# Strassen-like down projections: seven products per row pair in a macaron decoder layer on eight cores

### What does this kernel compute?

```python
D_MODEL, BATCH, SEQ, D_FF = 1024, 8, 4096, 2816

def rmsnorm(x, g):
    x32 = x.astype(jnp.float32)
    r = lax.rsqrt(jnp.mean(x32 * x32, axis=-1, keepdims=True) + EPS)
    return (x32 * r * g.astype(jnp.float32)).astype(x.dtype)

def swiglu(h, w1, w3, w2):
    return (jax.nn.silu(h @ w1) * (h @ w3)) @ w2

def reference(x, mem, ...):
    for l in range(DEPTH):
        x = x + 0.5 * swiglu(rmsnorm(x, ffn1_norm[l]), ffn1_w1[l], ffn1_w3[l], ffn1_w2[l])
        x = x + hybrid_mixer(rmsnorm(x, mix_norm[l]), ...)
        x = x + cross_attention(rmsnorm(x, xa_norm[l]), rmsnorm(mem, mem_norm[l]), ...)
        x = x + 0.5 * swiglu(rmsnorm(x, ffn2_norm[l]), ffn2_w1[l], ffn2_w3[l], ffn2_w2[l])
    return rmsnorm(x, final_norm)
```

### What does the change do?

Both down projections use seven products for each pair of output blocks `(i, i + 4)`, inner blocks in pairs `(2k, 2k + 1)` and the two token chunks: 7 x 11 matmuls in place of 8 x 11, per `i` in 0 to 3. VectorE forms four weight combinations of 128x1408 per `i` (`w2_sums`) and four token differences of 128x5632 per block (`token_sums`, `token_sums_2`, `token_sums_4`), the first two of them after the last gates of the block. Products share PSUM banks, and each is added from there to the blocks of x that it serves: 7 additions per `i` or a few more, for 4 before. x is loaded into one of two buffers and added to in place, the differences lie in the other buffer, and x of the next tile's second chunk is loaded once product 6 of the last pair has run. The gated values become f16. The norms move: squares are formed pair by pair in the down projection, both final norms and one first norm of tiles 1 to 3 are finished inside the following up projection, and the mixer's first q projections run four abreast on `hT` as it comes.

The diff, cut to its core:

```diff
-SLOT_ELEMS = 4096
+SLOT_ELEMS = 4224
+W2Q = 1408
...
+A, B, C, D_, E_ = range(5)
+DOWN_BANKS = [(6, 7, 2, 3, 5), (0, 1, 4, 5, 7)]
+NORM_BANK = 3
+STEADY = [(1, A, True, [(0, 0)]), (2, B, True, [(0, 0)]), (6, A, False, [(0, 1)]), (5, C, True, [(1, 1)]),
+          (7, A, False, [(1, 1)]), (3, C, False, [(0, 1)]), (4, A, False, [(1, 0)])]
+FIRST_CHUNK_EARLY = [(1, A, True, [(0, 0)]), (2, B, True, [(0, 0)]), (6, A, False, [(0, 1)]), (4, D_, True, [(1, 0)]),
+                     (7, A, False, [(1, 0), (1, 1)]), (5, C, True, [(1, 1), (0, 1)]), (3, E_, True, [(0, 1)])]
+SUMS_EARLY = [(5, C, True, [(1, 1)]), (1, A, True, [(0, 0)]), (4, D_, True, [(1, 0)]), (6, A, False, [(0, 1)]),
+              (2, B, True, [(0, 0)]), (7, A, False, [(1, 0), (1, 1)]), (3, C, False, [(0, 1)])]
+QUARTER = {1: (0, 0), 2: (0, 1), 6: (0, 2), 7: (1, 0), 4: (1, 1), 3: (1, 2)}
+
+
+def down_plan(t, layer, i):
+
+    if i < 3:
+        return STEADY
+    return SUMS_EARLY if layer == 1 and t + 1 < NT else FIRST_CHUNK_EARLY
...
-    xT = sb("xT", [128, 8, T], F32)
+    xbuf = [sb(f"xbuf{i}", [128, 2, 8, SUB], F32) for i in range(2)]
...
-    gated = ov("gated", 0, [128, NJ, T], BF16)
-    sl_t = [ov(f"sl{i}", (44, 45, 94, 95)[i], [128, SUB], BF16) for i in range(4)]
-    T4 = ov("T4", 90, [128, 4, SUB], F16)
+    gated = ov("gated", 0, [128, NJ, T], F16)
+    sl_t = [ov(f"sl{i}", (44, 45, 62, 63)[i], [128, SUB], F16) for i in range(4)]
...
+    rstdG = over("rstdG", state, 4, [128, SUB], F32)
+    sqM = over("sqM", memT, 0, [128, 8, SUB], BF16)
+    sqraw = ov("sqraw", 46, [128, 2, 2, SUB], BF16)
+    sqacc = ov("sqacc", 50, [128, 2, SUB], BF16)
+    T1d = [over(f"T1d{i}", xbuf[i], 16, [128, 11, SUB], F16) for i in range(2)]
+    T2dx = [over(f"T2dx{i}", xbuf[i], 27, [128, 5, SUB], F16) for i in range(2)]
+    T2dm = over("T2dm", memT, 0, [128, 6, SUB], F16)
...
+    def w2_quarter(t, l, i, n):
+        if n == 5:
+            e, off = SLOT.get(("s2", t, l, i), (0, 0))
+            return slots_h[e][:, off:off + W2Q].rearrange("p (a b) -> p a b", b=128)
+        half, q = QUARTER[n]
+        return slots_h[SLOT.get(("w2", t, l, i + 4 * half), 0)][:, q * W2Q:(q + 1) * W2Q].rearrange("p (a b) -> p a b", b=128)
+
+    def b_block(t, n, k):
+
+        if n in (1, 7):
+            return gated[:, 2 * k, sl(0 if n == 1 else 1)]
+        if n in (2, 3):
+            return gated[:, 2 * k + 1, sl(0 if n == 2 else 1)]
+        if n == 5:
+            return T1d[1 - t % 2][:, k, :]
+        if n == 6:
+            return T2dx[1 - t % 2][:, k, :] if k < 5 else T2dm[:, k - 5, :]
+        return hT[:, k, sl(1)] if k < 8 else T4[:, k - 8, :]
...
         def down_loads(t, l, home):
-            for m in range(8):
-                load(("w2", t, l, m, 0), w2_d[l][m], ("down", t, l, m, 0 if m < 3 else 1), home[m])
-            for m in range(3, 8):
-                SLOT[("w2", t, l, m, 1)] = home[m]
-                AT[(f"slot{home[m]}", "w2", t, l, m, 1)] = AT[(f"slot{home[m]}", "w2", t, l, m, 0)]
-            for m, old in ((2, 7), (1, 6), (0, 5)):
-                load(("w2", t, l, m, 1), w2_d[l][m], ("down", t, l, m, 1), i=home[old])
-            order[:] = [home[4], home[3], home[7], home[6], home[5]]
+            a0, b0, a1, b1, e = home
+            for i, (a, b) in enumerate([(a0, b0), (a1, b1), (a0, b0), (a1, b1)]):
+                if i >= 2:
+                    pool.wait_ge(S["w2sum"], at("w2sum", t, l, i - 2, 4))
+                if i == 1:
+                    SUM_AFTER[("s2", t, l, 0)] = last_reader[a1]
+                    SLOT[("s2", t, l, 0)] = (a1, 2 * W2Q)
+                load(("w2", t, l, i), w2_d[l][i], ("dn", t, l, i, last_of(t, l, i, (1, 2, 6))), a)
+                load(("w2", t, l, i + 4), w2_d[l][i + 4], ("dn", t, l, i, last_of(t, l, i, (7, 4, 3))), b)
+                if i > 0:
+                    SUM_AFTER[("s2", t, l, i)] = last_reader[e]
+                    SLOT[("s2", t, l, i)] = (e, 0)
+                    last_reader[e] = ("dn", t, l, i, 5)
+            pool.wait_ge(S["w2sum"], at("w2sum", t, l, 3, 4))
+            order[:] = [a0, b0, e, a1, b1] if down_plan(t, l, 3) is SUMS_EARLY else [a0, b0, a1, e, b1]
             turn[0] = 0
...
                 load_chunk(2 * t + 2)
+                sp.wait_ge(S["mm"], at("mm", "dn", t, 1, 3, 6))
                 load_chunk(2 * t + 3)
...
-            norms = down_norms(t, l)
-            for s, m in down_order():
-                wv = v3(weights("w2", t, l, m, s), NJ, 128)
-                early, late = (max(at("gated", t, l, j, s_) for j in js for s_ in (0, 1) if s_ <= s)
-                               for js in (range(NJ - 2), range(NJ)))
-                pe.wait_ge(S["gated"], early)
-                b = ring()
-                group(("down", t, l, m, s), b, ("x", f"d{l}", t, m, s),
-                      [(banks[b], wv[:, j, :], gated[:, j, sl(s)], j == 0, j == NJ - 1) for j in range(NJ)],
-                      late={NJ - 2: ("gated", late)})
-                for what, kind_, t_, c_ in norms.get((s, m), []):
-                    if what == "rest":
-                        ones(kind_, t_, c_)
+            down(t, l)
+
+        def down(t, l):
+            for i in range(4):
+                for n, bank, fresh, _ in down_plan(t, l, i):
+                    b = DOWN_BANKS[i % 2][bank]
+                    key = ("dn", t, l, i, n)
+                    late = {}
+                    if i == 0 and n == 1:
+                        pe.wait_ge(S["gated"], at("gated", t, l, NJ - 3, 0))
+                        pe.wait_ge(S["gated"], at("gated", t, l, NJ - 3, 1))
+                        late = {10: [("gated", at("gated", t, l, NJ - 2, 0))]}
+                    if i == 0 and n == 2:
+                        late = {10: [("gated", at("gated", t, l, NJ - 1, s)) for s in range(2)]}
+                    if n in (1, 2):
+                        weights("w2", t, l, i)
+                    elif n == 4:
+                        weights("w2", t, l, i + 4)
+                        pe.wait_ge(S["dsum"], at("dsum", t, l, 4, 11))
+                    else:
+                        pe.wait_ge(S["w2sum"], at("w2sum", t, l, i, {5: 1, 7: 2, 6: 3, 3: 4}[n]))
+                        if n != 3:
+                            pe.wait_ge(S["dsum"], at("dsum", t, l, {5: 1, 7: 3, 6: 2}[n], 11))
+                    wv = w2_quarter(t, l, i, n)
+                    group(key, b, ("x", "update", t, l, i, n),
+                          [(banks[b], wv[:, k, :], b_block(t, n, k), fresh and k == 0, k == 10) for k in range(11)],
+                          adds=not fresh, late=late)
+                    if i == 3 and n == 5 and down_plan(t, l, 3) is FIRST_CHUNK_EARLY:
+                        ones("mix" if l == 0 else "fin", t, 0, NORM_BANK)
...
+        def w2_sums(t, l, i):
+            v = {n: w2_quarter(t, l, i, n) for n in range(1, 8)}
+            for half in range(2):
+                a = SLOT.get(("w2", t, l, i + 4 * half), 0)
+                dve.wait_ge(S[f"slot{a}"], at(f"slot{a}", "w2", t, l, i + 4 * half))
+            if SUM_AFTER.get(("s2", t, l, i)) is not None:
+                dve.wait_ge(S["mm"], at("mm", *SUM_AFTER[("s2", t, l, i)]))
+            if i == 1:
+                dve.wait_ge(S["mm"], at("mm", "dn", t, l, 0, 5))
+            dve.tensor_tensor(out=v[5], in0=v[7], in1=v[4], op=ALU.add).then_inc(S["w2sum"], tick("w2sum", t, l, i, 1))
+            dve.tensor_tensor(out=v[7], in0=v[1], in1=v[7], op=ALU.subtract).then_inc(S["w2sum"], tick("w2sum", t, l, i, 2))
+            dve.wait_ge(S["w2sum"], at("w2sum", t, l, i, 1))
+            dve.tensor_tensor(out=v[6], in0=v[5], in1=v[1], op=ALU.subtract).then_inc(S["w2sum"], tick("w2sum", t, l, i, 3))
+            dve.wait_ge(S["w2sum"], at("w2sum", t, l, i, 3))
+            dve.tensor_tensor(out=v[3], in0=v[2], in1=v[6], op=ALU.subtract).then_inc(S["w2sum"], tick("w2sum", t, l, i, 4))
+
+        gv = gated[:].rearrange("p (k a) n -> p k a n", a=2)
+
+        def token_sums(t, l, lo, hi):
+
+            b11, b12, b22 = gv[:, lo:hi, 0, sl(0)], gv[:, lo:hi, 0, sl(1)], gv[:, lo:hi, 1, sl(1)]
+            first = T1d[1 - t % 2][:, lo:hi, :]
+            for j in (2 * hi - 2, 2 * hi - 1):
+                for s in range(2):
+                    dve.wait_ge(S["gated"], at("gated", t, l, j, s))
+            dve.tensor_tensor(out=first, in0=b12, in1=b11, op=ALU.subtract).then_inc(S["dsum"], tick("dsum", t, l, 1, hi))
+            dve.tensor_tensor(out=b12, in0=b22, in1=b12, op=ALU.subtract).then_inc(S["dsum"], tick("dsum", t, l, 3, hi))
+            if lo < 5:
+                top = min(hi, 5)
+                dve.wait_ge(S["dsum"], at("dsum", t, l, 1, hi))
+                dve.tensor_tensor(out=T2dx[1 - t % 2][:, lo:top, :], in0=gv[:, lo:top, 1, sl(1)], in1=T1d[1 - t % 2][:, lo:top, :],
+                                  op=ALU.subtract).then_inc(S["dsum"], tick("dsum", t, l, 2, top))
+
+        def token_sums_2(t, l):
```

(187 more changed lines are left out.)

254 lines of the change are left out of this document (147 added, 107 removed), and 2 rows, old and new, of the table SIGNALS.

### Where does the old version spend its time?

The page is one execution under the profiler, slowest core; times in us unless marked ns, Lnnn a source line. Parts: engine busy times, 40 slices in busy tenths (PEclk is TensorE's granted clock), DMA queues, the critical chain, the costliest instruction groups (busy, mean ns, idle before and its releaser), DMA issues.

```text
span 3113.7 us, 44099 instructions; the slowest of 8 cores (3085.7 to 3113.7 us)
## 1 busy us (share of the span) xinstructions
PE 3053.7 (98%) x15196; PEld 1428.5 (46%) x15196; DVE 1699.4 (55%) x2404; ACT 1123.9 (36%) x1565; POOL 185.1 (6%) x300
## 2 busy tenths in 40 slices
PE   7999999999999999999999999999999999999998
PEld 3544454444444445444444445444444444544443
DVE  3122467666465347666556345766655624676652
ACT  3121352434243145143424225433433414524431
POOL 0000000100000000000000000010000000001000
PEclk8889999999999999999999999999999999999999
DMA  9667542525756644424665573343567463422354
GB/s 179 97 134 120 83 80 43 149 50 87 120 118 99 99 71 79 120 43 82 102 137 90 86 117 69 55 122 55 91 101 139 85 109 62 89 75 55 68 91 108
DMA packets 51235, 292.47 MB, mean 94 GB/s; under 512 B 5568, under 2 KB 5712, under 8 KB 25808
## 3 DMA queue, kind: packets, MB, share of 16 engines
q0 software_dynamic: 38944, 249.33, 46.6%
q1 hardware_dynamic: 12080, 40.30, 3.8%
HBM read 495.94 MB, written 22.02 MB: 166 GB/s over the span
## 4 chain that ended last, share of the span: by engine, by line
PE 93%; DVE 3%; DMA 2%; issue 1%; ACT 0%; DVEq 0%; SPq 0%; ACTq 0%; POOLq 0%
PE psum_all L496 92%; DMA sb_sloth<-ffn_w 1%; PE psum_all L507 1%; DVE sb_hT L1168 1%; DMA sb_slot<-xa_wo 1%; DVE sb_hT L1165 0%; DMA sb_sloth<-w_in 0%; DVE sb_xT L1523 0%; DMA ov_xin<-x 0%; DVE ov_gated L1173 0%; DVE ov_ga_hi L1484 0%; DVE ov_pwA L1452 0%; ACT ov_rstd L894 0%; DVE ov_pwB L1457 0%; DVE ov_dfT L1461 0%
## 5 line engine op out<-in xcount | busy, mean ns | idle before, releaser
L496 PE MATMUL psum_all<-sb_hT,sb_sloth 128*128 128x512 f16 (+1 forms) x5984 | 1358.2, 384 | 22.6 <-DMA sb_sloth<-ffn_w 11.1
L496 PEld LDWEIGHTS psum_all<-sb_hT,sb_sloth 128*128 128x128 f16 (+1 forms) x5984 | 585.1, 99 | 729.6 <-issue 107.5
L496 PE MATMUL psum_all<-ov_gated,sb_slot 128*128 128x512 bf16 x2816 | 611.4, 379 | 0.0
L496 PEld LDWEIGHTS psum_all<-ov_gated,sb_slot 128*128 128x128 bf16 x2816 | 275.6, 98 | 332.2
L878 ACT ACTIVATE ov_sq<-sb_xT 128x2048 bf16<-128x2048 f32 x64 | 122.2, 1909 | 712.8 <-DVE sb_xT L1282 407.2
L496 PE MATMUL psum_all<-ov_T,sb_sloth 128*128 128x512 f16 x1512 | 346.9, 379 | 5.3 <-DVE sb_hT L1204 5.2
L1223 DVE TENSOR_TENSOR ov_scratch<-psum_all,ov_scratch 128x1024 f32<-128x1024 f32 x126 | 154.3, 1225 | 215.4 <-PE psum_all L496 215.2
L496 PEld LDWEIGHTS psum_all<-ov_T,sb_sloth 128*128 128x128 f16 x1512 | 147.2, 98 | 185.8 <-issue 22.8
L1173 DVE TENSOR_TENSOR ov_gated<-psum_all,ov_sl 128x512 bf16<-128x512 f32 x163 | 110.8, 687 | 192.9 <-PE psum_all L496 174.4
L901 ACT ACTIVATE ov_sl<-psum_all 128x512 bf16<-128x512 f32 x163 | 96.2, 590 | 225.1 <-PE psum_all L496 224.9
L918 ACT ACTIVATE ov_scratch<-psum_all 128x1024 f32<-128x1024 f32 x126 | 129.0, 1024 | 127.2 <-PE psum_all L496 127.2
(11 more groups left out here) (164 smaller groups left out, 2897.1 us busy)
## 6 DMA issues: line engine op xcount, KB each, us to landing
sb_sloth<-ffn_w POOLq DMA_DIRECT2D x88, 1024.0 KB, 9.6
sb_slot<-ffn_w POOLq DMA_DIRECT2D x88, 704.0 KB, 11.6
sb_sloth<-w_in POOLq DMA_DIRECT2D x44, 1024.0 KB, 11.2
ov_xin<-x SPq DMA_DIRECT2D x14, 1024.0 KB, 19.9
out<-sb_xT SPq DMA_DIRECT2D x14, 1024.0 KB, 9.3
sb_slot<-w_up_a POOLq DMA_DIRECT2D x8, 1024.0 KB, 9.3
sb_slot<-w_mix_out POOLq DMA_DIRECT2D x8, 1024.0 KB, 9.4
sb_slot<-kq_s POOLq DMA_DIRECT2D x8, 1024.0 KB, 8.7
```

What stands on the lines that cost most here:

```text
L496: ins = pe.matmul(o, a, r, start=first, stop=last, skip_group_check=adds)
```

### How long did it take before?

| what | value |
|---|---|
| time, three runs | 3095.03, 3178.87, 3501.99 us (median 3178.87) |
| the profiled execution | span 3113.7 us on the slowest core (3085.7 to 3113.7 us over the cores) |
| busy over the span | PE 98% (3053.7 us), DVE 55%, ACT 36%, POOL 6% |
| chain that ended last | PE 93%, DVE 3%, DMA 2%, issue 1% |
| granted clock, cores 0 to 7 | 0.987, 0.986, 0.995, 0.996, 0.987, 0.987, 0.986, 0.987 |
| 20 to 30 us of the span | PE busy 3.02 us, granted clock 0.50 |
| 120 to 200 us / 200 to 300 us | granted clock 0.81 / 1.00 |
| median landing: a down-projection load / half a chunk of x | 11.6 us (704 KB) / 19.9 us (1024 KB) |
| longest waits of PE, in total | on feed-forward weights 11.1 us (2 times), on x 6.6 us (4), on squares 6.1 us (3) |

### What was expected?

TensorE, busy 98% of the span, was taken to set the end. Terms: -76 us of matmuls, +78 of pauses, +32 of half clock, norms and late x, so +34 on about 3100: 3134 us, range 3080 to 3185.

### What happened to the run time?

The edit cost 2.6% of the run time.

| | before | after |
|---|---|---|
| fastest runs | 3095.03 us | 3167.75, 3170.20, 3192.91 us |
| median of all runs | 3412.85 us (5 runs) | 3192.91 us (5 runs) |
| ratio after / before | | 1.026, 95% interval 1.015 to 1.037 |
| profiled execution, slowest core | span 3113.7 us | span 3165.8 us |
| cores with no stretch at clock 0.81 | 3085.7, 3092.6 us | 3151.5 to 3165.8 us, middle 3161.0 |

The kernel became slower by 2.6%. Single executions on this chip are sometimes 3 to 20% longer for either kernel, which is why the medians of all runs say little here; the ratio leaves those out. A smaller effect matters for the reading: sometimes some cores run one stretch of about 159 us near the start at a granted clock of 0.81, worth 20 to 26 us.

A forecast was written before the change was run, and what follows sets the result against it.

The forecast's parts named there:

- the half clock behind pauses: TensorE after each down-projection start pause: drops to half clock, perhaps 1.5 us each, 12 us in all.
- moved norms and late x: Mixer entry: first norm exposed, 2 us in 4 tiles, 8 us; tiles 1 to 3: late x delays squares, 12 us.
- Saved matmuls: Eight down projections: each drops 44 of 352 matmuls at 0.217 us, taking 76 us off TensorE's path.
- The pause at the start of each down projection: Product 6 waits for VectorE's sums behind the last gate: seven times 10.5 us and once about 4, 78 us.

### Why the prediction missed

The forecast was 3134 us in a range of 3080 to 3185, most likely within 2% of the time before. The two fastest runs took 3168 and 3170 us; the ratio to before is 1.026, and the median of all runs, 3193 us, lies outside the range. The direction was right and the largest cost was foreseen. The forecast of +34 us failed in two terms: the half clock behind pauses, forecast at 12 us and measured at 30, and the waits beside the pauses, forecast at 20 us (moved norms and late x) and measured at 35. 16 more matmuls, 3.5 us, were not listed at all.

- **Saved matmuls, 76 us.** Right: 352 products fewer at 0.217 us. Net of 16 more matmuls for the norms' sums, TensorE's work fell by 73 us.
- **The pause at the start of each down projection, 78 us.** Right in mechanism and nearly in size: 9.45 us seven times and 5.96 us once, 72.1 us. The four token differences of 3.09, 3.08, 1.48 and 1.75 us stand between the last gate and product 6. With three of them formed as the gates come, the pause was 2.72 us and the kernel took 3119 us, 50 us less. A pause of 10.5 us was forecast; the sums behind the gate took 9.1 us where 10.0 were forecast, which is most of the difference. In the first tile 5.96 us stood where about 4 were forecast.
- **Half clock behind a pause, guessed at 1.5 us each, 12 us in all.** This term failed most, in its size and in where it falls. It was 2.4 us on average behind each down-projection pause, 19 us in all, and 8 us more behind the waits at the tile boundaries, where none was forecast; together with the first 50 us the trace has 31.6 us against 1.9 before. With TensorE kept busy through the down-projection pauses by 320 matmuls whose results nobody reads, the kernel took 3150 us, 18 us less, so this is time and not only a reading.
- **The moved norms and the late x, guessed at 8 + 12 us.** The kinds were right, the list was short. The mixer's entry costs 10.6 us, the wait on squares at the boundaries 11 to 18 us over the cores. Not listed were the last token difference of the up projection (10.1 us against 5.2), the gates (8.7 against 3.3), the first norm of the second feed-forward block (+3.5) and 16 more matmuls (3.5). The token difference comes late at three tile boundaries: there VectorE begins the stack of work that ends with it after 4.29 us of idle time, in which it waits for ScalarE, which itself waits for a group of matmuls and then has a table load of 1.28 us. With eight plain products in place of seven, and everything else of the change kept, the kernel took 3139 us against 3096 before: this frame alone costs 43 us, and none of it is the seven products.

The main cause of the outcome is thus in two parts, both measured. The seven products save 76 us and pay 72 us of pauses and 19 us of half clock for them, so the change has no gain to show; as built they add 30 us, of which 2 to 9 us are not accounted for. The frame that they came with (x in place in two buffers that also hold the differences, norms moved into the next up projection) adds the other 43 us. The forecast had the pauses of the first part, and it valued the second at 20 us.

What the 43 us are made of can be read from the traces of the version with eight products and of the kernel before: 32 us of idle time more (10 at the mixer's entry, 10 for squares, 5 for the last token difference, 3.5 for the first norm of the second feed-forward block, the rest in small ones), 11 us of half clock and 3.5 us of matmuls, measured between two cores that lie 52 us apart. What stays open is how they divide between the moved norms and the shared buffers. Only the late load of x was tried by itself, with its first half asked for 7 us earlier, and that was worth 6 us in two runs. A version with the sums spread and the pauses filled, or with the norms put back, was not run.

### What carries over to other kernels?

When work moves from the engine at the limit to another, ask first what that engine does in the microseconds before the first product that needs it: here a stack of 9.1 us of sums, met eight times, cost nearly as much (72 us) as 352 matmuls saved (76 us), and forming them piece by piece as their inputs came gave 50 us back. Charge a pause of TensorE with its half-clock tail, also a shorter one: here 2.4 us on average behind 9.45 us of idle time, and still 2.0 us behind 2.72 us. And price the room that the new scheme needs: a shared buffer or a moved norm can bring a wait in each tile (1 to 7 us here); these waits and the half clock behind them made up nearly all of the 43 us.

### What did the runs show of the hardware?

- Between 2.72 and 9.45 us the length of a pause changed its tail little. Behind 2.72 us of idle time TensorE ran 8 to 14 matmuls at 0.43 us in six of seven cases and none in the seventh; behind 9.45 us 7 to 14 of them. Pauses of 3.2 us had a tail in some tiles and none in others. After the first 50 us of three traces (the changed kernel, the version with the differences formed as the gates come, the one with useless matmuls in the pauses) the pauses of 0.97 to 1.8 us that stood by themselves had none.
- Some cores run one stretch of about 159 us at granted clock 0.81 near the start, and it is worth 20 to 26 us to the whole execution: runs of one kernel lie in two groups (3096 and 3116 us before, 3139 and 3163 with eight plain products, 3150 and 3177 with useless matmuls in the pauses). Cores have it in pairs (0, 1 and 4 to 7 in the profile of before; 6, 7 in that with the differences formed as the gates come; 2, 3, 6, 7 with eight products). The Trainium skill, page "TensorE: Matmul & The Clock Gate", section "Seeing it yourself", tells of a limit to 13/16 of the clock for a whole die of four cores, held while the load lasts. The level agrees (0.81), but in the profile of before cores 2 and 3 were free of it while 0 and 1 had it, and it ended after 159 us although the load went on; for these executions the measurement decides.
- A two-input VectorE operation on f16 took 0.55 ns an element (5632 in 3.09 us), one that reads f32 from PSUM about 1.2 (1024 in 1.22 us). The Trainium skill, page "VectorE: DVE Perf Modes", section "Side-by-side: where the cycles go for N=2048 bf16", has such an operation do two 16-bit elements a cycle at best. By its figures (0.96 GHz and some 158 cycles beside the elements) 5632 elements take 3.1 us, an estimate, and the trace agrees (3.09 us).
